# Issuing a quarter of the expert weight transfers from ScalarE's queue instead of SyncE's

## The edit

Who issues which transfers.

Numbers 14, 15, 20, 21, 22 and 23 of every round leave SyncE's list. ScalarE issues 14 and 15 after its copy of the turned mask, and 20 to 23 after its copy of the hidden rows of pair 1, each behind the same wait on `moe_used`; number 14 of round 0, which has a slot of its own, stays with SyncE. ScalarE loads the group's number for a round into a register. Two transfers of context weights that stood behind number 14 now stand behind 13.

```diff
+        BY_ACT = (14, 15, 20, 21, 22, 23)
...
+            FIRST_SP = [j for j in range(NM) if j not in BY_ACT]
...
-            for j in range(MRING + len(EXTRA), NM):
-                sp.wait_ge(S("moe_used"), j - MRING + 1)
-                expert_dma(j, 0)
+            for j in FIRST_SP:
+                if j >= MRING + len(EXTRA):
+                    sp.wait_ge(S("moe_used"), j - MRING + 1)
+                    expert_dma(j, 0)
...
-            ctx_behind = {(1, 1): 0, (1, 6): 1, (1, 14): 2, (2, 4): 3, (2, 14): 4}
+            ctx_behind = {(1, 1): 0, (1, 6): 1, (1, 13): 2, (2, 4): 3, (2, 13): 4}
...
-                for j in range(NM):
+                for j in FIRST_SP:
                     sp.wait_ge(S("moe_used"), r * NM + (NM + j - MRING + 1))
                     expert_dma(j, g)
...
+                if isinstance(r, int) and r == 0:
+                    g = 0
+                elif isinstance(r, int):
+                    g = act.value_load(RT[0:1, r + 1:r + 2], min_val=0, max_val=NG - 1)
+                else:
+                    g = act.value_load(RT[0:1, bass.ds(r + 1, 1)], min_val=0, max_val=NG - 1)
+
+                def second_dma(j):
+
+                    act.wait_ge(S("moe_used"), at(NM, j - MRING + 1))
+                    src = a["w2"][0, bass.ds(g * EPG + moe_order[j][1], 1), :, :].rearrange("o (c p) n -> p (o c) n", p=P)
+                    act.dma_start(expert_slot(j, False).rearrange("p (c n) -> p c n", c=2), src)\
+                       .then_inc(S(f"arr_m{moe_slot(j)}"), 16)
+
+                for j in (14, 15):
+                    if not (isinstance(r, int) and r == 0 and j in EXTRA):
+                        second_dma(j)
                 for p in range(PAIRS):
                     if p + 1 < PAIRS:
                         sigmoid(p + 1)
                     act.wait_ge(S("hht_ps"), at(PAIRS, p + 1))
                     nc.scalar.activation(HHT[:, p % 2].rearrange("p c s -> p (c s)"), B[6 + p % 2][:, 0:2 * P], ACT.Copy)\
                       .then_inc(S("hht"), 1)
+                    if p == 1:
+                        for j in (20, 21, 22, 23):
+                            second_dma(j)
```

More of the change, by code:

```diff
@@ L1277, in context @@
                 (context_keys if kind == "kc" else context_values)(c, bank).then_inc(S("ctx_done"), 1)
-            for r in range(3):
+            moe_round(0)
+            act.wait_ge(S("table"), 1)
+            for r in (1, 2):
                 moe_round(r)
-            act.wait_ge(S("table"), 1)
             rounds = act.value_load(RT[0:1, 0:1], min_val=4, max_val=ROUNDS)
```

## The program it belongs to

```python
def hierarchical_moe(h, w_rg, b_rg, w_re, b_re, w1, w3, w2):
    # top-1 of 8 groups, then top-2 of the 8 experts in it
    ...
    def expert_block(args):
        xblk, e = args
        return (jax.nn.silu(xblk @ w1[e]) * (xblk @ w3[e])) @ w2[e]
    ...
```

## The kernel as it stood

| what | value |
|---|---|
| median time | 1265.73 us |
| profiled execution, its own time | 1264.93 us |
| its span | 1263.1 us |
| TensorE busy | 1190.9 us (94%) |
| ScalarE busy | 212.7 us (17%) |
| bytes read from HBM | 321.70 MB |
| mean granted TensorE clock | 0.994 |
| expert transfers in the first or slot tiles (`AR`, `ring`) | 64 and 128 of 1024 KB |
| their median time from issue to landing | 17.3 and 17.1 us |

### Profiler output for the unedited kernel

How to read it: one execution, slowest core, us unless ns; L and a number is a source line. 1 busy time by engine, 2 the same in 40 slices (tenths; PEclk the granted TensorE clock), 3 DMA queues, 4 the chain that set the end, 5 groups by cost and what they waited for, 6 DMA issues and landing times.

```text
span 1263.1 us, 14644 instructions
## 1 busy us (share of the span) xinstructions
PE 1190.9 (94%) x6037; PEld 824.5 (65%) x6037; DVE 310.9 (25%) x665; ACT 212.7 (17%) x437; POOL 110.6 (9%) x118
## 2 busy tenths in 40 slices
PE   6999998999999999998988888899999999999998
PEld 5887987888444535333332333688888888876687
DVE  1145349413111110110101020220001016526612
ACT  1232553203000000000000000220000000035501
POOL 0016037001000000000000000000000000125300
PEclk9999999999999999998999999999999999999999
DMA  9789322384799999999999999944444544444300
GB/s 321 263 280 325 128 100 67 101 328 165 289 406 410 411 411 417 415 417 417 418 417 419 416 420 396 306 146 146 154 159 140 167 137 164 163 144 127 99 2 34
DMA packets 149632, 323.54 MB, mean 256 GB/s; under 512 B 8671, under 2 KB 111562, under 8 KB 133194
## 3 DMA queue, kind: packets, MB, share of 16 engines
q1 hardware_dynamic: 143648, 315.27, 66.6%
q0 software_dynamic: 1536, 4.20, 1.1%
q10 hardware_dynamic: 4394, 3.31, 0.8%
HBM read 321.70 MB, written 1.05 MB: 256 GB/s over the span
## 4 chain that ended last, share of the span: by engine, by line
PE 86%; DMA 6%; ACT 2%; issue 2%; DVE 1%; POOL 1%; ACTq 0%; SPq 0%; DVEq 0%; POOLq 0%
PE bank L576 34%; PE bank L867 16%; PE bank L579 12%; PE bank L906 8%; DMA AR<-in_w 6%; PE bank L846 3%; PE bank L879 2%; PE bank L944 1%; PE bank L1003 1%; PE bank L990 1%; PE bank L882 1%; PE bank L1023 1%; PE bank L1036 1%; PE bank L747 1%; PE bank L641 1%
## 5 line engine op out<-in xcount | busy, mean ns | idle before, releaser
L576 PE MATMUL bank<-HT,ring 128*128 128x256 f32 x1760 | 384.0, 379 | 0.0
L576 PEld LDWEIGHTS bank<-HT,ring 128*128 128x128 f32 x1760 | 332.8, 190 | 44.7 <-issue 0.4
L867 PE MATMUL bank<-ring,AR 128*64 128x512 f32 x640 | 176.0, 605 | 20.5 <-DMA AR<-in_w 14.9
L867 PEld LDWEIGHTS bank<-ring,AR 128*64 128x64 f32 x640 | 55.6, 139 | 124.4 <-issue 123.8
L867 PE MATMUL bank<-AR 128*64 128x512 f32 x384 | 119.4, 613 | 0.3 <-issue 0.3
L906 PE MATMUL bank<-ring,AR 128*64 128x512 f32 x384 | 87.7, 598 | 11.3 <-ACT AR L1265 11.3
L1858 DVE TENSOR_TENSOR AR<-AR,bank 128x256 f32<-128x256 f32 x32 | 13.5, 422 | 286.0 <-ACT AR L1256 285.3
L579 PE MATMUL bank<-ring,HT 128*128 128x256 f32 (+1 forms) x384 | 81.8, 373 | 1.0 <-issue 1.0
L579 PEld LDWEIGHTS bank<-ring,HT 128*128 128x128 f32 x384 | 71.0, 190 | 10.2 <-issue 1.3
L579 PE MATMUL bank<-ring,AR 128*128 128x256 f32 x328 | 71.9, 380 | 3.2 <-DVE AR L1538 1.8
L1402 POOL TENSOR_TENSOR SM<-SM 128x2 f32<-128x2 f32 (+3 forms) x8 | 11.6, 1449 | 699.8 <-DVE SM L1520 650.6
(11 more groups left out here) (326 smaller groups left out, 1017.1 us busy)
## 6 DMA issues: line engine op xcount, KB each, us to landing
ring<-in_w SPq DMA_DIRECT2D x128, 1024.0 KB, 17.1
AR<-in_w SPq DMA_DIRECT2D x64, 1024.0 KB, 17.3
ring<-in_w_in SPq DMA_DIRECT2D x62, 1024.0 KB, 5.2
ring<-in_w_mod SPq DMA_DIRECT2D x12, 1024.0 KB, 6.2
AR<-in_w_in SPq DMA_DIRECT2D x5, 1024.0 KB, 17.1
ring<-in_w_out SPq DMA_DIRECT2D x4, 1024.0 KB, 5.1
ring<-in_w_ple_gate SPq DMA_DIRECT2D x4, 1024.0 KB, 9.5
ring<-in_w_out_conv SPq DMA_DIRECT2D x4, 1024.0 KB, 5.2
```

The lines of the kernel that those rows point to most:

```text
L576: mm = pe.matmul(bank[:, part * T:part * T + T], w[:, k, c0 + part * P:c0 + part * P + P], act[:, k, :], start=(k == 0), stop=(k == k_n - 1))
L867: mm = pe.matmul(bank[e * SLOT:e * SLOT + SLOT, :].rearrange("p (w n) -> p w n", w=2), XG[:, k, :], w, start=(k == 0), stop=(k == DK - 1))
```

## A guess before measuring

The prediction took transfers to bind the kernel while the experts run. It summed 1265.7 + 5.0 us of lag, less a small allowance for a better rate or less than equal share, to 1270 us, between 1260 and 1279.

## Timing with the edit

Run time went up by 3.0%.

The changed kernel takes 1303.14 us (median of 4 runs, 1301.62 to 1308.51) against 1266.1 us before (median of 4 runs): a ratio of 1.0298, with a 95% interval of 1.0262 to 1.0333. That is 37 us slower. The profiled execution has a span of 1299.8 us against 1263.1 us.

What follows compares the result with a forecast made beforehand.

Steps and rivals of the forecast that it cites:

- The bytes stay the same, so the steady rounds keep their pace: Steady expert rounds: 24 transfers of 2.50 us at 419 GB/s take 60.1 us, and that pace was expected to stay.
- 14 and 15 land ahead of 12 and 13, which land up to 5.0 us later, and this comes once: Last round, product of pair 2: sharing queues delays 12 and 13 by up to 2 x 2.50 = 5.0 us, not adding up.
- 20 to 23 are issued later, which could add 0 to 4 us: Two of the last four transfers wait for ScalarE's hidden-row copy behind pair 2; dry microseconds could add 0 to 4 us.
- Two queues move 2% more than one: Expert stage: some 9 us off 460 us, leaving about 1261.5 us with the lag; faster by over 0.3% had chance 0.22.

## Looking back

### Why the prediction was wrong

The forecast was slower, by about 4 us, to 1270 us with 1279 at the most; the kernel took 1303.14 us. The direction was right, and the main cause was not in the sum.

**The main cause.** ScalarE issues transfers 20 to 23 behind the product of pair 2. The two queues share the DMA engines, and SyncE's queue at that moment holds, and goes on getting, the first weights of the next round. Packet by packet they took turns, and with packets of 4 KB against 8 KB ScalarE's queue got 35% of the bytes (1.89 of 5.43 MB in 13 us), so its fourth transfer landed 29.8 us after its issue, behind transfers of the next round that SyncE had issued 14 us later. TensorE waited for ScalarE's transfers in the rounds (39.8 us in all at the second weights' matmuls, where before it waited there for none). While it waited it emptied no slots, so SyncE could issue little; when all that was issued had landed, the transfers stood still (182, 0, 60 and 302 GB/s in four slices of 1.6 us). The stage is bound by transfers, and these holes add up to some 34 us of its 37, by an estimate from the rates. With only 20 to 23 on ScalarE the kernel took 1306.43 us, the whole loss; with the same four issued as late but on SyncE's one queue it took 1271.02 us, and the fourth landed 16.5 us after its issue. With the second weights in runs of 8 KB, which raise ScalarE's share to 51%, the changed kernel took 1280.55 us, while the same runs on one queue moved the kernel before by only 2.8 us.

**"The bytes stay the same, so the steady rounds keep their pace": this step failed.** The rate of running transfers did stay, 417 GB/s with two queues against 418. But a pace set by bytes holds only while something is issued. A round took 64.7 us against 61.4 us late in the stage, and earlier more: the two rounds whose first products ended at 513.3 and 566.3 us before, 53.0 us apart, stood 69.4 us apart after (525.5 and 594.9). At 419 GB/s the 24 transfers of a round take 60.1 us, so the 53.0 us of before drew on transfers already landed; the changed kernel had holes there (231 GB/s from 580 to 600 us).

**"14 and 15 land ahead of 12 and 13, which land up to 5.0 us later, and this comes once": the passing and its size were right, "once" was wrong, and in the changed kernel something larger hid it.** With only 14 and 15 on ScalarE the kernel took 1277.23 us, 11 us more than before. Number 13 landed 4.7 us later after its issue in the second round and 5.3 us later in the fifth, and the rounds behind started 6.3 and 4.7 us further back, and the kernel did not catch up. In the last round, for which the 5.0 us were worked out, it landed no later after its issue than before (15.6 against 16.8 us). In the changed kernel TensorE waits long for first weights once (8.4 us, in the second round). In a late round number 13 lands 7.9 us after its issue, since the stall for number 23 has left the queue empty ahead of it.

**"20 to 23 are issued later, which could add 0 to 4 us": the right transfers, and the wrong cost.** The lateness alone is 3.4 us, inside what was said, though the sum of the forecast counted it as nothing. What was left out is that sharing works both ways. The forecast let ScalarE's transfers pass SyncE's, which is harmful for 14 and 15, and did not ask what SyncE's would pass: SyncE's queue, refilled with weights of the next round, passes the one that holds the four most urgent transfers.

**"Two queues move 2% more than one", the rival,** which the forecast named as the strongest way to a faster kernel, did not come: 417 GB/s in the 30 us in which both queues had transfers. The Trainium skill, "DMA: Bandwidth & Descriptors", section "Issuing engines are not separate DMA queues", says that transfers of all issuing engines run on the same 16 DMA engines and interleave, and that more issuers save only the time to issue. This trace agrees, with 417 GB/s against 418.

**The share.** While both queues had transfers, the engines moved as many packets of one as of the other (32 and 32 in 0.94 us), a packet being one run of 4 or 8 KB. Equal turns give a third and a half of the bytes; 35% and 51% were measured. The Trainium skill, same page, section "Queues, rings and completion order", says that a DMA engine goes round the queues that have work, a packet at a time, and puts a packet at typically 9 to 17 descriptors, the pieces that a transfer is cut into. This trace agrees with the turns, but a turn here was a single run: 497 of 508 packets were followed by one of the other queue.

### What to carry to other kernels

One queue that is issued in the order of use is a priority order. A second queue gave it up here, because transfers that were not yet needed shared the engines with those that were. Where transfers bind, ask of each queue what the other one will hold at the moment of issue, and look at the run lengths, which set the shares here. A consumer that stalls also frees no slots of its ring, so such a wait shows twice, as idle TensorE (39.8 us) and as transfer time that does not come back (some 34 us). It is the same loss, and the second is what the stage pays.

### What the runs showed of the hardware that was not expected

- Two full queues took turns of one contiguous run each, so the share of a queue went with the length of its runs: 35% of the bytes with 4 KB beside 8 KB, 51% with 8 KB beside 8 KB.
- Runs of 8 KB in place of 4 KB for a third of the transfers raised the rate of one queue from 418 to 422 GB/s (560 to 640 us), and took 2.8 us off.
- A transfer issued 14 us after another, on the other queue, landed 1.0 us before it (709.6 and 710.6 us).
